# Four token tiles in flight, norm weights and small tables reordered, and head 0's cache keys loaded during the token phase

## The edit

There are four token buffers in place of three, for which wk2 and wv2 now lie over kv23. The norm weights are loaded right behind the first tile, the parameter loads behind tile 3, and what is computed from them (tables_in, the exponential) moves from the start of the programs to tile 2, tables and tables_out to tiles 3 and 4. The two loads of head 0's cache keys are issued by GpSimd at stored tiles 2 and 3, in place of the end of the token phase. The late bias rows (rscr 2 to 7) are issued with head 1's queries, the pooling weights wp with head 4's.

```diff
-    NXS = 3
+    NXS = 4
...
-    norm_base = at[0] - 9216
+    norm_base = at[0] - 18432
...
-    xs.append(sb("xs2", [128, D], F32))
+    xs += [sb(f"xs{i}", [128, D], F32) for i in (2, 3)]
...
-    at[0] = norm_base + 9216
+    at[0] = norm_base + 18432
...
         for n in range(NT + 3):
             if n < NT:
                 x_turned(n)
-            if n == 1:
+            if n == 3:
                 tables()
...
     def act_program():
-        act.wait_ge(s_lam1, 1)
-        act.activation(out=lamt[:, 2:4], in_=lamt[:, 0:2], func=AF.Exp).then_inc(s_lam2, 1)
         act.wait_ge(s_cdve, 1)
...
             if 1 <= n <= NT:
                 evac_xt(n - 1)
+            if n == 2:
+                act.wait_ge(s_lam1, 1)
+                act.activation(out=lamt[:, 2:4], in_=lamt[:, 0:2], func=AF.Exp).then_inc(s_lam2, 1)
...
-        dve.wait_ge(d_par, 48)
...
-        dve.memset(values_of(2)[:, :, 128:129], 1.0)
...
+        def tables_in():
+            dve.wait_ge(d_par, 48)
...
+            dve.wait_ge(s_lam2, 1)
...
+            dve.wait_ge(d_oh, 32)
...
             if n == 2:
+                tables_in()
+            if n == 4:
                 tables_out()
...
+        dve.memset(values_of(2)[:, :, 128:129], 1.0)
         dve.memset(values_of(3)[:, :, 128:129], 1.0)
...
+        def cache_k(h, s):
+            if h < 8:
+                pool.dma_start(out=ktm[s][:, 0:16, :], in_=ck.ap()[s, 0:2048, h, :].rearrange("(t p) d -> p t d", p=128)).then_inc(d_k[s], 16)
+                pool.dma_start(out=ktm[s][0:16, 16, :], in_=ck.ap()[s, 2048:2064, h, :]).then_inc(d_k[s], 16)
...
             pool.wait_ge(s_cast, CASTS[2 * x + 2])
+            if x in (2, 3):
+                cache_k(0, x - 2)
...
         for s in range(2):
-            cache_k(0, s)
             cache_v(0, s)
-        pool.dma_start(out=rscr.ap()[2:8], in_=bass.AP(r8d, 2 * LTOT, [[LTOT, 6], [0, 128], [1, LTOT]])).then_inc(d_rscr2, 16)
-        pool.dma_start(out=wp[:], in_=w_pool.ap().rearrange("g (cc p) d -> p g cc d", p=128)).then_inc(d_wp, 16)
...
                 if kind == "q" and lab[2:] == (0, 0):
+                    if lab[1] == 1:
+                        pool.dma_start(out=rscr.ap()[2:8], in_=bass.AP(r8d, 2 * LTOT, [[LTOT, 6], [0, 128], [1, LTOT]])).then_inc(d_rscr2, 16)
+                    elif lab[1] == 4:
+                        pool.dma_start(out=wp[:], in_=w_pool.ap().rearrange("g (cc p) d -> p g cc d", p=128)).then_inc(d_wp, 16)
                     masked(lab[1])
...
     def sp_program():
         sp.dma_start(out=xs[0][:], in_=xin.ap()[R_SAMP:R_SAMP + 128, :]).then_inc(d_xs[0], 16)
-        with nc.allow_non_contiguous_dma(reason="tiny param loads"):
...
-        x_load(1)
         sp.dma_start(out=gbc[:], in_=gmix.ap().partition_broadcast(128)).then_inc(d_g, 16)
-        x_load(2)
+        for n in range(1, NXS):
+            x_load(n)
+        with nc.allow_non_contiguous_dma(reason="tiny param loads"):
...
```

More of the change, by code:

```diff
@@ L1139, in tables_out @@
             dve.tensor_copy(out=stateT[:, 1, :, :], in_=st[:, :, 32:48]).then_inc(free[b], 1)
+        def tables_in():
+            dve.wait_ge(d_par, 48)
+            dve.tensor_tensor(out=lamv[:, 0, :], in0=lamv[:, 0, :], in1=lamv[:, 1, :], op=ALU.mult)
+            mark(dve.tensor_tensor(out=lamv[:, 2, :], in0=lamv[:, 2, :], in1=lamv[:, 3, :], op=ALU.mult))
+            dve.reduce_sum(out=lamt[:, 0:1], in_=lamv[:, 0, :], axis=AX.X)
+            dve.reduce_sum(out=lamt[:, 1:2], in_=lamv[:, 2, :], axis=AX.X).then_inc(s_lam1, 1)
+            dve.wait_ge(s_lam2, 1)
+            mark(dve.tensor_tensor(out=lamt[:, 4:5], in0=lamt[:, 3:4], in1=lamt[:, 2:3], op=ALU.subtract))
+            dve.tensor_scalar(out=cols[:, C_NEGLAM:C_NEGLAM + 1], in0=lamt[:, 4:5], scalar1=-LAMBDA_INIT, scalar2=None, op0=ALU.add)
+            dve.tensor_scalar(out=g_sb[:], in0=g_sb[:], scalar1=1.0 - LAMBDA_INIT, scalar2=None, op0=ALU.mult)
+            dve.memset(tab[32:33, :], NEG)
+            mark(dve.memset(zer[:], 0.0))
+            dve.wait_ge(d_oh, 32)
+            dve.tensor_scalar(out=ohc[:, 0, :], in0=zer[:], scalar1=oh[:, OH_FAR:OH_FAR + 1], scalar2=None, op0=ALU.add)
+            dve.tensor_scalar(out=ohc[:, 1, :], in0=zer[:], scalar1=oh[:, OH_FB:OH_FB + 1], scalar2=None, op0=ALU.add).then_inc(s_oh, 1)
         dve.wait_ge(d_g, 16)
@@ L1433, in w_issue, with cache_v @@
             pool.dma_start(out=wsl[i % NW][:], in_=wsrc[i]).then_inc(d_w[i % NW], 16)
+        def cache_k(h, s):
+            if h < 8:
+                pool.dma_start(out=ktm[s][:, 0:16, :], in_=ck.ap()[s, 0:2048, h, :].rearrange("(t p) d -> p t d", p=128)).then_inc(d_k[s], 16)
+                pool.dma_start(out=ktm[s][0:16, 16, :], in_=ck.ap()[s, 2048:2064, h, :]).then_inc(d_k[s], 16)
+        def cache_v(h, s):
+            if h < 8:
+                pool.dma_start(out=vc[s][:, 0:16, 0:128], in_=cv.ap()[s, 0:2048, h, :].rearrange("(t p) d -> p t d", p=128)).then_inc(d_v[s], 16)
+                pool.dma_start(out=vc[s][0:16, 16, 0:128], in_=cv.ap()[s, 2048:2064, h, :]).then_inc(d_v[s], 16)
         for x, n in enumerate(STORED):
@@ L1622, in kv_store @@
                 sent[u] += 16
-        x_load(1)
         sp.dma_start(out=gbc[:], in_=gmix.ap().partition_broadcast(128)).then_inc(d_g, 16)
-        x_load(2)
+        for n in range(1, NXS):
+            x_load(n)
+        with nc.allow_non_contiguous_dma(reason="tiny param loads"):
+            sp.dma_start(out=cols[:, C_PSC:C_PSC + 8], in_=pool_scale.ap().rearrange("(c p) -> p c", p=128)).then_inc(d_par, 16)
+        sp.dma_start(out=g_sb[:], in_=gsub.ap().partition_broadcast(128)).then_inc(d_par, 16)
+        sp.dma_start(out=lamv[:].rearrange("p a b -> p (a b)"), in_=lam_in.ap().rearrange("a b -> (a b)").partition_broadcast(128)).then_inc(d_par, 16)
+        sp.dma_start(out=tab[0:32, :], in_=relb.ap()).then_inc(d_oh, 16)
+        sp.dma_start(out=oh[:], in_=ohd.ap()).then_inc(d_oh, 16)
         sp.wait_ge(s_st0, 1)
```

## The program it belongs to

```python
def _project(h, g_mix, w_in):
    proj = _rmsnorm(h, g_mix) @ w_in
    u = proj[..., :POOL_WIDTH]
    q = proj[..., POOL_WIDTH:POOL_WIDTH + QK_WIDTH].reshape(b, t, DIFF_HEADS, 2, HALF_DIM)
    k = proj[..., POOL_WIDTH + QK_WIDTH:POOL_WIDTH + 2 * QK_WIDTH].reshape(b, t, DIFF_HEADS, QK_DIM)
    v = proj[..., POOL_WIDTH + 2 * QK_WIDTH:].reshape(b, t, DIFF_HEADS, V_DIM)
...
        # streams that are running: the cache (2064 rows) stands before the 64 new rows
        u_s, q_s, k_s, v_s = _project(h_s, g_mix[l], w_in[l])
        k_all = jnp.concatenate([cache_k[l].astype(k_s.dtype), k_s], axis=1)
        v_all = jnp.concatenate([cache_v[l].astype(v_s.dtype), v_s], axis=1)
        b_s = _diff_attention(q_s, k_all, v_all, bias, mask, lam, g_subln[l], lambda_init)
        h_s = h_s + jnp.concatenate([a_s, b_s], axis=-1) @ w_out[l]
        h_s = _swiglu(h_s, g_ffn[l], w_gate[l], w_up[l], w_down[l])
```

## Baseline

| | us |
|---|---|
| median of 3 runs | 2229.29 |
| lowest and highest run | 2049.24, 2237.71 |
| the profiled execution's own time | 2049.85 |
| its span, slowest core | 2048.8 |
| spans of the 8 cores | 2023.4 to 2048.8 |
| TensorE (PE) busy | 1860.5 (91%) |
| VectorE busy | 734.8 (36%) |
| ScalarE busy | 473.5 (23%) |
| GpSimd busy | 242.1 (12%) |

### Profiler output for the unedited kernel

The page is one execution under the profiler, slowest core; times in us unless marked ns, Lnnn a source line. Parts: engine busy times, 40 slices in busy tenths (PEclk is TensorE's granted clock), DMA queues, the critical chain, the costliest instruction groups (busy, mean ns, idle before and its releaser), DMA issues.

```text
span 2048.8 us, 37650 instructions; the slowest of 8 cores (2023.4 to 2048.8 us)
## 1 busy us (share of the span) xinstructions
PE 1860.5 (91%) x14704; PEld 1069.0 (52%) x14704; DVE 734.8 (36%) x1478; ACT 473.5 (23%) x752; POOL 242.1 (12%) x265
## 2 busy tenths in 40 slices
PE   2985999999999788699989999999999999999995
PEld 1763767766775444244445444454545454444542
DVE  3632344334433243135102332415151523324158
ACT  2642444444444444022100000000000000000004
POOL 1031111112112641100100000000000000000000
PEclk9998999999999899899999999999999999999998
DMA  8569376556646452950776264453453553635204
GB/s 193 191 127 127 52 83 73 61 73 70 71 64 67 43 74 76 229 68 1 120 107 82 42 83 68 57 83 56 69 83 42 83 70 54 83 56 68 42 1 185
DMA packets 264627, 167.74 MB, mean 82 GB/s; under 512 B 130769, under 2 KB 253361, under 8 KB 259576
## 3 DMA queue, kind: packets, MB, share of 16 engines
q0 software_dynamic: 237056, 114.07, 44.7%
q1 hardware_dynamic: 27400, 51.26, 7.6%
HBM read 257.89 MB, written 21.45 MB: 136 GB/s over the span
## 4 chain that ended last, share of the span: by engine, by line
PE 79%; DMA 7%; DVE 5%; issue 4%; ACT 3%; POOL 2%; DVEq 0%; ACTq 0%; POOLq 0%; SPq 0%
PE score L865 16%; PE score L868 16%; PE bank L884 16%; PE bank L613 6%; PE bank L626 3%; PE score L839 3%; PE bank L741 3%; PE bank L839 2%; DMA wv<-w_in 2%; PE bank L597 2%; DMA wgu<-w_up 2%; PE score L699 2%; POOL ut L1526 1%; PE bank L768 1%; DMA ktm<-ck 1%
## 5 line engine op out<-in xcount | busy, mean ns | idle before, releaser
L865 PE MATMUL score<-abT,wgu 128*128 128x512 bf16 (+1 forms) x2112 | 368.8, 328 | 15.6 <-DMA wgu<-w_up 9.7
L868 PE MATMUL score<-abT,wgu 128*128 128x512 bf16 (+1 forms) x2112 | 364.7, 326 | 0.0
L884 PE MATMUL bank<-wd,actT 128*128 128x512 bf16 x1584 | 344.3, 379 | 11.2 <-DVE hres L1401 7.3
L1377 DVE TENSOR_TENSOR actT<-score,sgt 128x512 bf16<-128x512 f32 x132 | 73.7, 558 | 632.5 <-ACT sgt L1067 632.5
L1401 DVE TENSOR_TENSOR hres<-bank,hres 128x512 f32<-128x512 f32 x396 | 271.7, 691 | 69.4 <-PE bank L884 68.8
L865 PEld LDWEIGHTS score<-abT,wgu 128*128 128x128 bf16 x2112 | 179.2, 98 | 191.4 <-issue 22.1
L1067 ACT ACTIVATE sgt<-score 128x512 f32<-128x512 f32 x132 | 64.7, 490 | 916.7 <-PE score L868 916.7
L868 PEld LDWEIGHTS score<-abT,wgu 128*128 128x128 bf16 x2112 | 178.9, 98 | 166.1
L884 PEld LDWEIGHTS bank<-wd,actT 128*128 128x128 bf16 x1584 | 153.9, 98 | 198.4 <-issue 15.0
L981 ACT ACTIVATE pt<-score,cols 128x1024 bf16<-128x1024 f32 x128 | 141.9, 1113 | 202.0 <-PE score L699 105.4
L1567 POOL DMA_DIRECT2D wgu<-w_gate x22 | 25.2, 1147 | 746.8 <-PE score L868 592.9
(11 more groups left out here) (252 smaller groups left out, 1697.3 us busy)
## 6 DMA issues: line engine op xcount, KB each, us to landing
wgu<-w_gate POOLq DMA_DIRECT2D x22, 1024.0 KB, 9.6
wgu<-w_up POOLq DMA_DIRECT2D x22, 1024.0 KB, 13.7
wd<-w_down POOLq DMA_DIRECT2D x11, 2048.0 KB, 12.8
xs<-xin SPq DMA_DIRECT2D x17, 1024.0 KB, 6.2
w<-w_in POOLq DMA_DIRECT2D x28, 512.0 KB, 8.0
y<-hres SPq DMA_DIRECT2D x9, 1024.0 KB, 3.9
ktm<-ck POOLq DMA_DIRECT2D x16, 512.0 KB, 5.9
vc<-cv POOLq DMA_DIRECT2D x16, 512.0 KB, 9.0
```

The lines of the kernel that those rows point to most:

```text
L865: mm = pe.matmul(bkf(bA)[:, 0:n], lhsT=wgu[pair % 2][:, c, 0, sub * 128:(sub + 1) * 128], rhs=n2T[:, c, c0:c0 + n], start=(c == 0), stop=( ...
L868: mm = pe.matmul(bkf(bB)[:, 0:n], lhsT=wgu[pair % 2][:, c, 1, sub * 128:(sub + 1) * 128], rhs=n2T[:, c, c0:c0 + n], start=(c == 0), stop=( ...
L884: mm = pe.matmul(bkf(b), lhsT=actT[g % 2][:, i, tt * 128:(tt + 1) * 128], rhs=wd[g % 2][:, i, cb * 512:(cb + 1) * 512], start=(i == 0), st ...
L1377: dve.tensor_tensor(out=actT[g % 2][:, i, c0:c0 + n], in0=bkf(b)[:, 0:n], in1=sgt[k[0] % 2][:, 0:n], op=ALU.mult).then_inc(free[b], 1)
```

## Measured

The kernel now needs 0.6% less time.

| | before | after |
|---|---|---|
| undisturbed runs, us | 2049.24, 2047.35 | 2033.28 to 2042.09 (5 runs) |
| profiled execution, us | 2049.85 | 2037.79 |
| span of the slowest core | 2048.8 (core 3) | 2036.8 (core 4) |
| spans of the 8 cores | 2023.4 to 2048.8 | 2001.4 to 2036.8 |

The median after is 2036.8 us. The ratio to the kernel before is 0.994, 95% interval 0.9921 to 0.996: about 12 us of 2049 saved, clear of the noise, and within 2%. The median of before (2229.29 us) is no base for this: most of its runs fell in the state in which the cores of a die run at a lower clock, and the ratio leaves those out.

The account below looks back on a forecast made before the run. It took three DMA waits in the first 200 us as what the change acts on, with TensorE work after. Terms -12 - 2 - 3 + 3 = -14 us from 2049.2 gave 2035 us, 8 times in 10 between 2020 and 2051.

Parts of the forecast that it names:

- The term for the keys: Between token phase and attention: TensorE's 16.4 us wait for head 0's cache keys goes, counted as 12 us gained.
- the seam: Where token phase meets attention: TensorE waits 16.4 us for cache keys, first scores 18.2 us for the bias mask.
- the clock term: Same stretch, TensorE at a granted clock of 0.57: less idle time saves about 2 us more.
- all that follows 200 us: The kernel after its first 200 us: TensorE work that the change leaves alone.
- the deferral: Fewer loads in front of the bias mask: it comes earlier; no size of its own.
- The mask as a bound: At the first scores: an 18.2 us wait for the mask, behind GpSimd's cache issues, limits the gain, counted as 12 us.
- The keys' load in the token phase: Token phase: the load lands where DMA engines are 0.61 to 0.90 busy and competes with token tiles.
- my case for a slower kernel: Token phase: 24.7 us of key loading and earlier tiles delay wv and tiles, mask still holds; 2057 us.
- The fourth buffer: Token phase: about one tile, 5 us, of lead against a 15.3 us tile wait; counted as 3 us gained.
- 3 us lost at the start: Start of kernel: a further 1 MB tile ahead of the value weights costs 5 us; counted as 3 us lost.

## Review

### Why the prediction was right or wrong

**The main cause of the outcome.** The time fell by 0.6% (ratio 0.994, interval 0.9921 to 0.996) because the queue of transfers that GpSimd issues was relieved where the token phase meets attention. There TensorE had waited on average over the cores 7.7 us for head 0's cache keys and 4.2 us for a weight slice; both waits fell to 0, and the stretch from the first query projection to head 0's turned output fell from 112.4 to 100.6 us, 11.8 of 12.4 us in all. With the keys' load moved alone the ratio was 0.9964, with the late bias rows and pooling weights moved alone 0.9957, with both 0.9953, and with the front (four buffers, norm weights and small tables reordered) alone 0.9987, no measurable change.

**The sum was near, in part by luck.** I forecast 2035 us, 14 us under the 2049.2 us of the lowest run; the median was 2036.8 us. As a ratio that is 0.993 against 0.994, from runs of 2047 to 2049 us. The term for the keys was too large and a wait that I had not seen made up for it.

**Step that failed: the seam was read off one core, and one of its two waits was missed.** I took 16.4 us of waiting for the cache keys from the slowest core and counted 12 us of gain, plus 2 us for the clock. On the other seven cores that wait was 3.0 to 10.7 us. The keys' move alone shortened the stretch by 7.5 us on average, not 14. The granted clock of 0.57 from 160 to 180 us was that core's too: over the 8 cores it was 0.86 before and 0.89 after, and no run gives the clock term a share of its own. The rest came from a wait that the prediction did not have at all: four of the cores waited 6.7 to 10.0 us for a weight slice. These waits ended at 197 to 211 us, in the part that I had called left alone by the change (all that follows 200 us). On core 4 the slice landed 54.1 us after its issue, behind 1.6 MB of bias rows (some 28 us of it by the times of landing) and the pooling weights (5 us). Putting these later, with the keys left where they were, removed that wait and gave 0.43% by itself. I had read the deferral only as something that lets the mask come earlier, and in that run it did not: on the mean of the cores the mask was set 15.4 us after the first query projection, where it had been 14.6.

**The mask as a bound held, for two reasons and not one.** I said that the bias mask, set by GpSimd behind its issues of cache loads, bounds the gain and comes earlier with fewer loads in front. On the mean of the cores it was set 14.6 us after the first query projection before and 10.6 after. With the keys early and three buffers TensorE then waited 3.3 to 11.2 us on half of the cores for probabilities behind the mask, and in the changed kernel 1.2 to 8.7 us on four cores. On the four cores of the kernel before where the bias tile's own load cost GpSimd less than 1 us, its issues alone set the time, 11.0 to 11.2 us; on the three cores of the changed kernel where that load cost less than 2 us the mask was set at 6.9 to 7.8. This is the reason that I gave. On the other cores the load held the mask: on core 4 of the changed kernel GpSimd waited 10.4 us for it and the mask came at 14.1. That part I had not seen.

**The keys' load in the token phase cost little.** I feared that it would delay tiles, and my case for a slower kernel (2057 us) rested on it. With the keys moved alone ScalarE waited 4.2 to 14.5 us for token tiles, yet the last matmul of the key and value projections began at 140.7 us on the median core, after 140.6, and the phase ended 1.2 us later on the mean of the cores. In the changed kernel it ended at 140.9 after 140.7.

**The fourth buffer: right that it ends the tile wait, wrong that this is worth time.** I counted 3 us for it, and 3 us lost at the start. The 15.3 us that I set it against were the time of a transfer in the chain that ended last; ScalarE had waited 6.3 us for that tile. With the front alone the tile waits were gone, and the last matmul of the key and value projections began at 141.8 us. From the sixth tile's squares to the last tile's it took 65.4 us on the median core before and 62.8 in the changed kernel: 2.6 us won. But the sixth tile's squares began 4.5 us later, at 60.2 after 55.7. I had put that loss down to one more tile ahead of the value weights, 5 us. These landed only 1.7 us later (49.2 after 47.5). The DMA engines were not full until then either, as I had it: their share on core 3 before was 0.94 up to 40 us and 0.48 from 40 to 60. The larger part was the table products, which now stood between the value weights and the second tile: one tile earlier, they gave 3.0 of the 4.5 us back, while the value weights still landed at 49.7 us. At the end of the phase the losses and wins cancel: 140.9 us after 140.7, mean of the cores.

**What stays open.** Whether the front has a share in the time at all: the whole change stands at 0.994 and the same without the front at 0.9953, with intervals that overlap. The stretch behind the token phase is 100.6 us against 106.3. Of these 5.7 us, 2.6 are stalls in the middle of groups of matmuls (2.5 us after 5.1) and 1.9 are waits for the mask (2.0 after 3.8), each from one profiled execution; no run isolates whether the front causes either. Open too is what the early keys add to the late rows: without the front the ratio is 0.9953 with them and 0.9957 without, and as a mean of the cores and runs the late rows alone end 12.3 us earlier, both together 9.1.

### What to carry to other kernels

Look at a wait for a transfer on every core and ask what was issued ahead of it on the same queue: moving the load that is waited for, and moving what stands in front, relieve the same queue, and the two gains need not add up (here 7.5 and 3.1 us of the stretch alone, 6.1 together). Look too at the single transfer that is waited for: the median of its kind can be that of another slice. A load that nobody needs soon, here the pooling weights and the bias rows of later heads, costs by where it stands in the order of issue, even if nobody waits for it. When small work is moved out of a start that waits for a transfer, put it into the wait and not behind it: the tables behind the value weights cost some 3 us at the start of the token phase, which moving them ahead gave back.

### What was unexpected of the hardware

TensorE stalled in the middle of an accumulation, where the program has no wait. Late rows alone, core 4, TensorE in order of time:

```profile
159.75 0.29 PE L613 MATMUL bank<-w,xO 128*128 128x128 bf16 x2
...
172.95 1.68 PE L613 MATMUL bank<-w,xO 128*128 128x128 bf16 x14 [12.91 <-issue]
```

The 16 matmuls are one group; after two of its matmuls TensorE stood for 12.91 us. The same split, 2 and 14, came on four cores of the changed kernel (3.8 to 7.9 us), on core 0 of the kernel before (7.3 us) and in all six experiments, between 159 and 193 us, and there was a second fixed place in a product with the values (2.1 to 11.3 us). Counted in the trace, the first stall stands before the same matmul of the program on every core with a complete trace that stalls there, the 221st from the first query projection on. The 16 DMA engines were full (a share of 1.04) from 160 to 173 us. The profile counts the instruction queues (q8 and q14, 0.10 MB and 0.02 MB on core 4 of the kernel before from 140 to 215 us) on the same 16 engines. The page "Runtime: NRT & Kernel Launch" of the Trainium skill (section "Instruction fetch mechanics") says that each sequencer fetches its next block of instructions by a DMA queue of its own while it executes the present one, and that this is mostly hidden. A fixed place in the program and full DMA engines fit a late block, but no run here isolates it, so the cause is argued and not shown. By average it was no part of the gain: summed over the cores, such stalls of 2 us or more came to 19.9 us before and to 20.0 us after. Between the experiments they differ more, from 6.7 us (whole change, tables at tile 2) to 41.0 (keys and late rows, no front), and so blur what one profiled execution says of a stretch.

Further, one weight slice's time to landing went from 54.1 to 12.9 us on core 4 with its own size unchanged, by what was issued ahead of it.
